# The first weight unit ahead of the tokens, products of ones during the loads, and weight rests late in two tiles

### What does this kernel compute?

```python
def rmsnorm(x, g):
    xf = x.astype(jnp.float32)
    y = xf * lax.rsqrt(jnp.mean(xf * xf, axis=-1, keepdims=True) + RMS_EPS)
    return (y * g.astype(jnp.float32)).astype(x.dtype)
...
    for layer in range(DEPTH):
        hn = rmsnorm(h, norm_mix_g[layer])
        if layer < N_A_LAYERS:
            h = h + retention_mixer(hn, ret_w_in[layer], ret_gn_g[layer], ret_w_o[layer],
                                    cos_r, sin_r, valid)
...
    proj = hn @ w_in
    q = proj[..., :H * DK].reshape(B, L, H, DK)
    k = proj[..., H * DK:2 * H * DK].reshape(B, L, H, DK)
    v = proj[..., 2 * H * DK:2 * H * DK + H * DV].reshape(B, L, H, DV)
    q = apply_rope(q, cos, sin)
```

### What does the change do?

- The queue of loads begins with weight unit 0 and the vectors, then the first half of the tokens.
- ScalarE first takes a small Square (its table is loaded with it), then the high part of unit 0, ahead of the tokens; VectorE makes unit 0's rest ahead of the token rests. Unit 1 comes behind all eight token tiles, unit 2 in the middle of the squares.
- TensorE makes 18 products of ones with ones, 128 columns each, into a bank that is overwritten later.
- Tiles two and three take the 16 products of the weights' high part first and the eight of the rest behind them. The sum of squares moves from within tile two to behind tile three.
- The product for the bias rows, which waits for the second part of the tables, comes two tiles later, and so does its copy on VectorE.

```diff
+WARM = 18
...
+            load(0, weights[0])
+            sp.dma_start(vec[:, :], vectors_in).then_inc(vec_loaded, 16)
             sp.dma_start(h[:, 0:4, :], tokens_in[:, 0:4, :]).then_inc(tok_loaded[0], 16)
-            sp.dma_start(vec[:, :], vectors_in).then_inc(vec_loaded, 16)
-            load(0, weights[0])
             sp.dma_start(h[:, 4:, :], tokens_in[:, 4:, :]).then_inc(tok_loaded[1], 16)
...
+            def low_weights_late(high, low, cols):
...
+                pe.wait_ge(S("w_hi_ready"), n + 1)
+                for k in range(DT):
+                    wh = w_hi[:, n % SPLITS, k * P:(k + 1) * P]
+                    begun = mm(dst[:, 0:cols], wh, high(k), start=k == 0, stop=False)
+                    if k == 0:
+                        begun.then_inc(unit_begun, 1)
+                    mm(dst[:, 0:cols], wh, low(k), start=False, stop=False)
+                pe.wait_ge(S("w_lo_ready"), n + 1)
+                for k in range(DT):
+                    last = mm(dst[:, 0:cols], ring_lo[:, unit % SLOTS, k * P:(k + 1) * P], high(k), start=False,
+                              stop=k == DT - 1)
                 last.then_inc(tile_done, 1)
...
             pe.wait_ge(S("consts_set"), 1)
+            for _ in range(WARM):
+                mm(bank[7][:, 0:P], ones, ones, start=True, stop=True)
...
-            def mix_sum(k):
-                if k == 4:
-                    row_norm("mix0", T0)
-
-            first_ready = [split_ready("mix0"), mix_sum, None, None]
             for hh in range(RH):
                 assert pos[1] == at["qk", hh]
-                for t in range(4):
-                    dense(DT, x_hi, x_lo, T0, first_ready[t] if hh == 0 else None)
                 if hh == 0:
-                    pe.wait_ge(rel_loaded, 16)
-                    pe.wait_ge(tab_loaded, 16)
-                    mm(bank[4][0:AH, :], relb[0:BUCKETS + 1, :], C("bucket", 0, 512, BUCKETS + 1), start=True,
-                       stop=True).then_inc(S("first_sums"), 1)
+                    dense(DT, x_hi, x_lo, T0, split_ready("mix0"))
+                    low_weights_late(x_hi, x_lo, T0)
+                    low_weights_late(x_hi, x_lo, T0)
+                    row_norm("mix0", T0)
+                    dense(DT, x_hi, x_lo, T0)
+                else:
+                    for t in range(4):
+                        dense(DT, x_hi, x_lo, T0)
                 for t in range(4):
                     dense(DT, x_hi, x_lo, T0)
+                    if hh == 0 and t == 1:
+                        pe.wait_ge(rel_loaded, 16)
+                        pe.wait_ge(tab_loaded, 16)
+                        mm(bank[4][0:AH, :], relb[0:BUCKETS + 1, :], C("bucket", 0, 512, BUCKETS + 1), start=True,
+                           stop=True).then_inc(S("first_sums"), 1)
...
             act.wait_ge(S("eps_set"), 1)
+            fn(rms[:, 0:1], eps_t[:, 0:1], ACT.Square)
+            highs(-1, 1)
             act.wait_ge(vec_loaded, 16)
             for half in range(2):
                 act.wait_ge(tok_loaded[half], 16)
                 for k in range(4 * half, 4 * half + 4):
                     fn(hn_hi[:, k, :], h[:, k, :], ACT.Copy, scale=V("mix0", k)).then_inc(S("x_hi_ready"), 1)
-                highs(-1, half + 1)
+            highs(-1, 2)
             for k in range(DT):
+                if k == 4:
+                    highs(-1, 3)
                 fn(sq[:, k, :], h[:, k, :], ACT.Square).then_inc(squared, 1)
...
+            lows_upto(1)
+            dve.wait_ge(vec_loaded, 16)
             for k in range(DT):
-                if k == 4:
-                    lows_upto(1)
...
             lows_upto(2)
             for k in range(1, DT - 1):
+                if k == 4:
+                    lows_upto(3)
                 dve.wait_ge(squared, k + 1)
                 add_square(sq, k, 0, T0)
             lows_upto(4)
...
                 ret_rope(hh)
-                if hh == 0:
-                    dve.wait_ge(S("first_sums"), 1)
-                    nc.vector.tensor_copy(bias_w, bank[4][0:AH, :]).then_inc(S("first_rows"), 1)
-                else:
+                if hh:
                     o_low(hh - 1)
                 lows(at["v", hh])
                 lows(at["v", hh] + 1)
+                if hh == 0:
+                    lows(at["v", hh] + 2)
+                    dve.wait_ge(S("first_sums"), 1)
+                    nc.vector.tensor_copy(bias_w, bank[4][0:AH, :]).then_inc(S("first_rows"), 1)
                 lows(at["v", hh] + 3)
```

More of the change, by code:

```diff
@@ L874, in dense @@
                     last = mm(dst[:, 0:cols], wl, high(k), start=False, stop=k == K - 1)
+                last.then_inc(tile_done, 1)
+            def low_weights_late(high, low, cols):
+                t, unit = pos[1], pos[0] // UB
+                assert pos[0] % UB == 0 and t < BANKS
+                pos[1] += 1
+                pos[0] += DT
+                n, dst = split_no[unit], bank[t]
+                pe.wait_ge(S("w_hi_ready"), n + 1)
[9 more added lines that the diff above has]
+                              stop=k == DT - 1)
                 last.then_inc(tile_done, 1)
@@ L2257, in _ @@
             nc.vector.memset(sc_r[T0 - last_lo:P, 0, SC_W - (T0 - last_lo):SC_W], 0.0).then_inc(S("consts_set"), 1)
-            dve.wait_ge(vec_loaded, 16)
             def mod_add(g):
```

### Where does the old version spend its time?

The page is one execution under the profiler, slowest core; times in us unless marked ns, Lnnn a source line. Parts: engine busy times, 40 slices in busy tenths (PEclk is TensorE's granted clock), DMA queues, the critical chain, the costliest instruction groups (busy, mean ns, idle before and its releaser), DMA issues.

```text
span 1297.5 us, 24295 instructions
## 1 busy us (share of the span) xinstructions
PE 1272.8 (98%) x9407; PEld 1117.8 (86%) x9407; DVE 823.2 (63%) x1503; ACT 609.0 (47%) x1035; POOL 54.2 (4%) x94
## 2 busy tenths in 40 slices
PE   6999999999999999999999999999999999999997
PEld 6999999999999999889999999999999964444444
DVE  7577667588776577666888766868656742223224
ACT  5555655454444565565544446657644531111112
POOL 0000020000000000000000000000000000000000
PEclk9999999999999999999999999999999989999999
DMA  9875455466666644335667776532145659999994
GB/s 387 190 249 194 147 178 212 169 222 228 209 227 233 208 163 138 107 102 199 236 231 237 249 231 239 164 131 94 53 162 205 223 208 402 426 423 426 424 426 169
DMA packets 71192, 295.80 MB, mean 228 GB/s; under 512 B 9718, under 2 KB 10742, under 8 KB 60208
## 3 DMA queue, kind: packets, MB, share of 16 engines
q1 hardware_dynamic: 59440, 259.48, 54.3%
q0 software_dynamic: 11648, 34.86, 8.9%
HBM read 287.76 MB, written 11.53 MB: 231 GB/s over the span
## 4 chain that ended last, share of the span: by engine, by line
PE 94%; DVE 2%; DMA 2%; ACT 1%; issue 0%; DVEq 0%; SPq 0%; ACTq 0%
PE bank L870 21%; PE bank L874 20%; PE bank L873 20%; PE bank L1613 12%; DMA tab<-pairs_in 2%; PE bank L1563 1%; PE bank L1112 1%; PE bank L1564 1%; PE bank L1408 1%; PE bank L1418 1%; PE bank L1010 1%; PE bank L984 1%; PE bank L1090 1%; PE bank L1424 1%; PE bank L1191 1%; PE bank L897 0%
## 5 line engine op out<-in xcount | busy, mean ns | idle before, releaser
L2208 DVE TENSOR_TENSOR ring_low<-ring,w_hi 128x1024 fp32r<-128x1024 f32 x292 | 355.1, 1223 | 156.6 <-ACT w_hi L1711 155.2
L870 PE MATMUL bank<-hn_hi,w_hi 128*128 128x272 f32 (+1 forms) x1416 | 410.7, 290 | 11.0 <-DVE ring_low L2208 11.0
L874 PE MATMUL bank<-hn_hi,ring_low 128*128 128x272 f32 (+1 forms) x1416 | 405.1, 286 | 0.0
L873 PE MATMUL bank<-hn_low,w_hi 128*128 128x272 f32 (+1 forms) x1416 | 404.2, 285 | 0.0
L1711 ACT ACTIVATE w_hi<-ring 128x1024 fp32r<-128x1024 f32 x292 | 302.2, 1051 | 109.1 <-PE bank L870 98.5
L870 PEld LDWEIGHTS bank<-hn_hi,w_hi 128*128 128x128 f32 x1416 | 268.3, 189 | 12.7 <-issue 11.8
L874 PEld LDWEIGHTS bank<-hn_hi,ring_low 128*128 128x128 f32 x1416 | 268.4, 190 | 0.0
L873 PEld LDWEIGHTS bank<-hn_low,w_hi 128*128 128x128 f32 x1416 | 268.0, 189 | 0.3
L870 PE MATMUL bank<-arena_r,w_hi 128*128 128x256 f32 (+1 forms) x784 | 224.5, 286 | 0.5 <-DVE ring_low L2208 0.5
L874 PE MATMUL bank<-arena_r,ring_low 128*128 128x256 f32 (+1 forms) x784 | 223.1, 285 | 0.0
L873 PE MATMUL bank<-arena_r,w_hi 128*128 128x256 f32 (+1 forms) x784 | 222.7, 284 | 0.0
(11 more groups left out here) (477 smaller groups left out, 1642.4 us busy)
## 6 DMA issues: line engine op xcount, KB each, us to landing
ring<-weights SPq DMA_DIRECT2D x300, 512.0 KB, 3.6
ring<-pairs_in SPq DMA_DIRECT2D x42, 1024.0 KB, 17.0
mod_part<-mod_rows POOLq DMA_DIRECT2D x40, 512.0 KB, 4.7
w_late<-pairs_in SPq DMA_DIRECT2D x14, 1024.0 KB, 15.1
tab<-pairs_in SPq DMA_DIRECT2D x14, 1024.0 KB, 16.7
arena<-pairs_in SPq DMA_DIRECT2D x12, 1024.0 KB, 16.9
ring<-pairs_in SPq DMA_DIRECT2D x12, 512.0 KB, 4.3
tab<-tables SPq DMA_DIRECT2D x1, 2858.0 KB, 17.4
```

What stands on the lines that cost most here:

```text
L870: begun = mm(dst[:, 0:cols], wh, high(k), start=k == 0, stop=False)
L873: mm(dst[:, 0:cols], wh, low(k), start=False, stop=False)
L874: last = mm(dst[:, 0:cols], wl, high(k), start=False, stop=k == K - 1)
L2208: tt_(ring_lo[:, slot, :], ring[:, slot, :], w_hi[:, n % SPLITS, :], ALU.subtract).then_inc(S("w_lo_ready"), 1)
```

### How long did it take before?

| what | value |
|---|---|
| time, three runs | 1297.14 us (1294.91 to 1297.76) |
| the profiled execution's own time | 1299.3 us |
| its span in the trace | 1297.5 us |
| TensorE busy | 1272.8 us, 98% |
| VectorE busy | 823.2 us, 63% |
| ScalarE busy | 609.0 us, 47% |
| idle before products of line 870, group one | 11.0 us |

### Did it help?

The edit hardly moved the run time (+0.29%).

The changed kernel takes 1301.22 us in the median of 22 runs (1298.03 to 1304.55), against 1297.36 us for the kernel before (22 runs, 1294.91 to 1300.23). The ratio is 1.0029, with a 95% interval of 1.0021 to 1.0036: 3.9 us slower, where 3.6 us faster had been forecast.

A forecast was written before the change was run, and what follows sets the result against it. TensorE, busy 98% of the span, was taken to bound the kernel. The fifth tile, waiting until 23.4 us where the fourth before ended at 26.98, gave a gain of 3.6 us: 1293.5 us, 8 in 10 between 1291.3 and 1296.3.

The forecast's parts named there:

- the last one of the sum: Rest of the kernel after the start: paced by TensorE, loads included, so the gain of 3.6 us should arrive whole.
- their own 0.95 us on TensorE: Bias-row product on TensorE: costs 0.95 us on either side, before and after the change.
- The ones were to end at 8.2 us: Start, TensorE: 18 products of ones from 1.3 us take 6 us at half rate, 0.9 at full.
- The first tile was to start at 8.2: Start: first tile starts at 8.2 us, at full rate; vectors and tokens land at about 6 us.
- The sum of squares: Start, TensorE: three tiles of 3.0 us each end at 17.3, the sum of squares behind them at 18.2 us.
- the forecast of 5.1 us to the weight rest of the fifth tile: VectorE makes the fifth tile's weight rest 5.1 us behind the sum of squares, as in the kernel before.
- the wait was 2.2 us (2.1 forecast): TensorE ahead of the fifth tile: fourth tile ends at 21.2 us, then some 2.1 us of waiting for the weight rest.
- Fifth tile: Fifth tile waits until 23.4 us; before, the fourth ended at 26.98; gain 3.6 us.
- the ones take over the half rate: Start, TensorE: products of ones take the 6 us of half rate, so the first tile runs at full rate.
- The rival named for a slower result: Start: ones fail and the new wait drops the rate, both slow stretches paid, 1299.9 us; slower at all had chance 0.06.
- The first half: Of the rival for a slower result: the products of ones last to 9 us without raising the rate.
- The second half: Of the rival for a slower result: the new wait ahead of the fifth tile drops the rate again.

### Why was the prediction wrong?

It had forecast 1293.5 us, 3.6 us faster; measured were 1301.2 us, 3.9 us slower (1.0029, interval 1.0021 to 1.0036).

**The main cause.** The change put the product for the bias rows, and VectorE's copy of them, two tiles later. That copy releases GpSimd's in-order queue: the 2 MB write of the bias rows, four zero fills, `c_rows`, and then the first block of `mod_rows`. The queue began at 35.30 us in place of 31.47, the block was issued at 92.85 in place of 89.78, and VectorE, which comes to it in the middle of the second head, stood still for 7.0 us in place of 1.6. ScalarE waited 1.7 us for `c_rows` of the same queue. TensorE then waited for the sums of squares and the weight rests behind it. The stretch from the second gate tile to the reciprocal of that head grew from 9.46 to 13.97 us: 4.5 us lost, against 2.3 us won up to there. What was left, 1.9 us behind from the third head on, stayed unchanged to 594 us. With only the bias rows moved, on the kernel before, the time was 1301.15 us against 1297.18. With all of the change but the two waiting instructions put at the end of the head, it was 1294.97, and the trace was 2.5 us ahead.

**The step that failed** is the last one of the sum: that the rest of the kernel is paced by TensorE, loads included, so the gain should arrive whole. One chain was not paced by TensorE: the queue on GpSimd, 58.3 us from its first issue to the first `mod_rows` issue before and 57.6 in the changed kernel. Its start moved later while its user moved earlier, by 3.8 and 2.3 us together 6.1. The prediction charged the moved bias rows only with their own 0.95 us on TensorE and never asked who reads their result. It could have been seen before: VectorE already waited 1.62 us for that block in the kernel before, so any further delay lengthened its wait at once. Only 0.9 us more of wait was free. In all five traces in which the wait was long (6.37 to 7.89 us), the stretch to the reciprocal was 9.46 us plus what the wait had over 2.5 us; at 1.62 and 1.96 us it was 9.46. Here the shift of 6.1 us, less the 0.8 us by which the queue ran shorter, made 5.4 us more of wait, and 4.5 of them were lost.

**The start was right in its parts and too large in its sum.** The ones were to end at 8.2 us and ended at 8.06. The first tile was to start at 8.2 and started at 8.68, as the tokens landed at 7.4 and not at 6 (in five other executions with this order of loads between 6.8 and 8.3); its blocks then came one token rest apart, about 0.41 us, not the 0.375 of three products, and it ended at 12.05, not 11.2. The sum of squares ended at 19.17, not 18.2. From there the forecast of 5.1 us to the weight rest of the fifth tile held (5.1; 18.2 and 5.1 make 23.3, where it wrote 23.4), and the wait was 2.2 us (2.1 forecast). Fifth tile: 24.43 us against 23.4, so the gain there was 2.55 us (26.98 less 24.43) and not 3.6; at the second head it was 2.3, and 2.2 us in the medians where nothing stood in its way.

**The slow first products.** It was forecast that the ones take over the half rate, and they did in the traces. In the kernel before, 26 products filled 5.99 us; in the changed one 49 filled 6.00 us in the same stretch. Without the ones the half rate came back, from 9.65 to 15.66 us, and the time was 1303.15 us; that difference of 1.9 us is not clear of the noise of six executions. How much there is to win also depends on the execution: with the old start the half rate lasted 6.0 us in one trace and 3.1 in another (10.95 to 14.03). The forecast took the 6.0 for fixed.

**The rival named for a slower result** was that the ones fail and the new wait lowers the rate again, for 1299.9 us. The first half didn't happen. The second half does in some executions: the granted clock was 0.63 from 24 to 27 us in one repeat, and 1.00 in the two other traces of the changed kernel, with the same wait of 2.2 us. The Trainium skill, page "TensorE: Matmul & The Clock Gate", Part 1, says that the throttled state is the default and that activity releases it; these stretches agree, as the lower clock stood each time behind an idle stretch. It is not what made the kernel slower: at like mean clocks the loss was 3.5 and 4.1 us.

**Open** is where 1 to 3 us of the loss arise in the longer executions: the three traced ones were short (1298.2, 1299.0 and 1298.3 us) and stood 1.9, 2.8 and 1.1 us behind the one trace of the kernel before once the head-two wait was over. That one trace has the long half rate of 6.0 us at its start. An execution of the kernel before with the short one would stand about 1.1 us further ahead, which may be a part of the missing size; this is argued and not measured.

### What carries over to other kernels?

When an instruction moves later, follow its result through every queue that it releases, to the last reader, however far; here the reader came 60 us later, on an engine that was 63% busy. A background transfer chain has a slack of its own: read it as the wait of its first user in the profile before, and compare it with the shift on both ends, the start's delay plus the user's gain. What is free is only as much wait as the bounding engine does not feel, here 0.9 us. Compare traces at the same instruction, again and again along the span: where their distance stays constant, nothing more happens. A wait of an in-order engine for background work belongs behind the work that the bounding engine needs: the same two instructions, put at the end of the head, turned 1301.2 us into 1295.0.

### What did the runs show of the hardware?

- A wait of TensorE for 4.2 us was followed by a granted clock of 0.50 (row 27 to 30 us) and products 0.23 us apart until 31.4 us, so a late load was paid twice. Waits of 2.0 to 2.2 us were followed by a lower clock in some executions (0.50 from 26 to 28 us) and not in others of the same kernel (1.00 there). In the trace of the kernel before the clock also fell without any idle stretch on record (0.50 from 786 to 788 us), a few us behind products of one column each; it put that trace 1.1 us back.
- The first products ran at half rate though the granted clock stands at 1.00 there: for 6.0 us before (11.01 to 17.04) and without the ones (9.65 to 15.66), for 3.1 us with only the bias rows moved (10.95 to 14.03). The start-to-start distance of products showed it (0.23 against 0.13 us), the clock column did not. The products of ones, the same in five traces, took from 5.69 to 7.16 us.
- With 4.5 MB on GpSimd's queue (2 MB of bias rows, four fills of 0.5 MB, `c_rows`) the last fill was through 57 to 60 us after the first issue in eight traces, while the other queue loaded weights. The Trainium skill, page "DMA: Bandwidth & Descriptors", "Queues, rings and completion order", says that each DMA engine takes turns between the queue rows that have work; no run here took the weight loads away to see the queue alone.
